# A two-layer hybrid decoder trunk on one core: the order in which VectorE and ScalarE work through a gated unit

**Trace summary.** How to read it: one execution, slowest core, us unless ns; L and a number is a source line. 1 busy time by engine, 2 the same in 40 slices (tenths; PEclk the granted TensorE clock), 3 DMA queues, 4 the chain that set the end, 5 groups by cost and what they waited for, 6 DMA issues and landing times.

```text
span 933.5 us, 12971 instructions
## 1 busy us (share of the span) xinstructions
PE 918.5 (98%) x4203; PEld 758.1 (81%) x4203; DVE 732.1 (78%) x1286; ACT 440.6 (47%) x615; POOL 27.2 (3%) x55
## 2 busy tenths in 40 slices
PE   7999999999999999999999999999999999999996
PEld 6788888788888888888888888888878888888885
DVE  5988888768756988888889888887676689888884
ACT  6453444456444444435365353444575463444432
POOL 1000000000000000000000000000411000000000
PEclk9999999999999999999999999999999999999999
DMA  8765665448624665656457565664350187565622
GB/s 267 231 214 191 188 217 179 153 144 291 225 96 157 209 216 179 204 179 197 149 172 246 178 196 191 188 216 136 136 180 5 47 283 230 184 219 178 200 94 70
DMA packets 122101, 168.83 MB, mean 181 GB/s; under 512 B 8588, under 2 KB 98772, under 8 KB 122068
## 3 DMA queue, kind: packets, MB, share of 16 engines
q1 hardware_dynamic: 121936, 168.35, 56.2%
q10 hardware_dynamic: 132, 0.04, 0.0%
HBM read 167.31 MB, written 1.05 MB: 180 GB/s over the span
## 4 chain that ended last, share of the span: by engine, by line
PE 87%; DVE 5%; DMA 3%; ACT 2%; issue 2%; POOL 0%; SPq 0%; DVEq 0%; POOLq 0%; ACTq 0%
PE acc L1115 28%; PE proj L1099 18%; PE proj L1101 18%; PE proj L1100 18%; DVE scratch L783 2%; DVE in_lo L711 2%; DMA raw_out<-in_w_ff_out 1%; DVE out_lo L718 1%; PE tp L1150 1%; ACT in_hi L424 1%; DMA raw_in<-in_w_ff_in 1%; PE tp L1163 1%; DMA raw_in<-in_attn_w_qkv 1%; PE proj L1291 1%; PE acc L1317 1%
## 5 line engine op out<-in xcount | busy, mean ns | idle before, releaser
L1099 PE MATMUL proj<-in_hi,xT_hi 128*128 128x512 f32 x848 | 332.2, 392 | 0.9 <-DVE gated L774 0.6
L1101 PE MATMUL proj<-in_hi,xT_lo 128*128 128x512 f32 x848 | 330.1, 389 | 0.0
L1100 PE MATMUL proj<-in_lo,xT_hi 128*128 128x512 f32 x848 | 330.0, 389 | 0.0
L711 DVE TENSOR_TENSOR in_lo<-raw_in,in_hi 128x1024 fp32r<-128x1024 f32 x212 | 251.1, 1224 | 41.5 <-ACT in_hi L424 41.0
L424 ACT ACTIVATE in_hi<-raw_in 128x1024 fp32r<-128x1024 f32 x212 | 212.8, 1050 | 16.9 <-PE proj L1101 6.0
L468 ACT ACTIVATE gated<-proj,rstd 128x256 f32<-128x256 f32 x88 | 41.7, 474 | 337.1 <-PE proj L1101 337.0
L783 DVE STREAM_TRANSPOSE scratch<-gated 32x128 f32<-32x128 f32 x640 | 193.5, 302 | 8.3
L1099 PEld LDWEIGHTS proj<-in_hi,xT_hi 128*128 128x128 f32 x848 | 159.2, 188 | 36.0 <-issue 1.3
L1101 PEld LDWEIGHTS proj<-in_hi,xT_lo 128*128 128x128 f32 x848 | 159.2, 188 | 33.1
L1100 PEld LDWEIGHTS proj<-in_lo,xT_hi 128*128 128x128 f32 x848 | 159.3, 188 | 32.4
L718 DVE TENSOR_TENSOR out_lo<-raw_out,out_hi 128x1024 fp32r<-128x1024 f32 x96 | 113.7, 1222 | 13.2 <-ACT out_hi L432 11.9
(11 more groups left out here) (105 smaller groups left out, 442.5 us busy)
## 6 DMA issues: line engine op xcount, KB each, us to landing
raw_in<-in_w_ff_in SPq DMA_DIRECT2D x352, 256.0 KB
raw_out<-in_w_ff_out SPq DMA_DIRECT2D x88, 512.0 KB, 4.2
raw_in<-in_conv_w_in SPq DMA_DIRECT2D x24, 512.0 KB
raw_in<-in_attn_w_qkv SPq DMA_DIRECT2D x12, 512.0 KB
raw_out<-in_conv_w_out SPq DMA_DIRECT2D x8, 512.0 KB, 5.5
raw_out<-in_attn_w_o SPq DMA_DIRECT2D x8, 512.0 KB, 3.7
x<-in_x SPq DMA_DIRECT2D x2, 512.0 KB, 4.8
scratch<-in_ln_final SPq DMA_DIRECT2D x1, 512.0 KB, 4.3
```

The lines of the kernel that those rows point to most:

```text
L711: dve.tensor_tensor(in_lo[:, slot, 2 * q:2 * q + 2, :], raw_in[:, 2 * q:2 * q + 2, :], in_hi[:, slot, 2 * q:2 * q + 2, :].bitcast(F32), AL ...
L1099: pe.matmul(proj[t][:, :], x_hi, in_hi[:, slot, k, :], start=(k == 0), stop=False)
L1100: pe.matmul(proj[t][:, :], x_hi, in_lo[:, slot, k, :], start=False, stop=False)
L1101: last = pe.matmul(proj[t][:, :], x_lo, in_hi[:, slot, k, :], start=False, stop=(k == KD - 1))
```

**Old kernel.**

| what | before |
|---|---|
| median of 3 runs | 935.6 us |
| profiled execution, its own time | 935.29 us |
| its span in the trace | 933.5 us |
| TensorE (PE) matmul busy | 918.5 us, 98% |
| VectorE (DVE) busy | 732.1 us, 78% |
| ScalarE (ACT) busy | 440.6 us, 47% |
| granted TensorE clock, all 40 slices | 9 tenths or more |
| VectorE transposes, line 783, 640 of them | 193.5 us busy, 302 ns each |
| VectorE `out_lo`, line 718, 96 of them | 113.7 us busy, 1222 ns each |
| share of the chain that ended last: PE, DVE, DMA, ACT | 87%, 5%, 3%, 2% |

**Reference program.**

```python
D_MODEL, SEQ, DEPTH, D_FF = 1024, 256, 2, 2816

def swiglu(x, w_in, w_out):
    gate, up = jnp.split(x @ w_in, 2, axis=-1)
    return (jax.nn.silu(gate) * up) @ w_out

for i in range(DEPTH):
    x = x + 0.5 * swiglu(rmsnorm(x, ln_ff1[i]), w_ff1_in[i], w_ff1_out[i])
    x = x + mixer(rmsnorm(x, ln_mix[i]))
    x = x + 0.5 * swiglu(rmsnorm(x, ln_ff2[i]), w_ff2_in[i], w_ff2_out[i])
out = rmsnorm(x, ln_final)
```

**Change tried.** In the middle units VectorE makes the two parts of `out_lo` (`split_out`) ahead of the sixteen transposes (`move_hidden`) and no longer behind them. ScalarE's `hidden_hi` comes ahead of the unit's first silu, and VectorE's `hidden_lo` ahead of the first `hidden`; both act on the unit before. The last two changes are also made in the last unit of each stage. No instruction is added or removed.

```diff
@@ ScalarE, a middle unit
                     def middle(j, par):
+                        hidden_hi(f, j - 1, (c + par + 1) % 2)
                         silu(c + j, u + j, 0)
-                        hidden_hi(f, j - 1, (c + par + 1) % 2)
                         split_in(u + j + 1, (u + par + 1) % 2, (0, 1, 2))
                         silu(c + j, u + j, 1)
                         split_in(u + j + 1, (u + par + 1) % 2, (3,))
@@ ScalarE, the last unit
                     j = NJ - 1
+                    hidden_hi(f, j - 1, (c + j - 1) % 2)
                     silu(c + j, u + j, 0)
-                    hidden_hi(f, j - 1, (c + j - 1) % 2)
                     split_out(o + j, (o + j) % 2)
@@ VectorE, a middle unit
                     def middle(j, par):
+                        hidden_lo(c + j - 1, (c + par + 1) % 2)
                         hidden(c + j, 0, (hT_moved, (NJ - 1) * f + j))
-                        hidden_lo(c + j - 1, (c + par + 1) % 2)
                         split_in(u + j + 1, (u + par + 1) % 2, (0, 1, 2))
                         hidden(c + j, 1)
                         split_in(u + j + 1, (u + par + 1) % 2, (3,))
+                        split_out(o + j, (o + par) % 2)
                         move_hidden(c + j)
-                        split_out(o + j, (o + par) % 2)
@@ VectorE, the last unit
                     j = NJ - 1
+                    hidden_lo(c + j - 1, (c + j - 1) % 2)
                     hidden(c + j, 0, (hT_moved, (NJ - 1) * f + j))
-                    hidden_lo(c + j - 1, (c + j - 1) % 2)
                     split_out(o + j, (o + j) % 2)
```

**Forecast.** The prediction took TensorE to bound the gated stages, so only waits could be taken back: 935.6 - 0.7 (stage ends) - 0.4 (first stage's start) = 934.5, and 934.7 us with part lost to following waits, range 933.8 to 935.6 us.

**After the run.** New time over old: 0.9976, so close to no change.

The changed kernel takes 933.49 us (median of 12 runs, 932.93 to 935.09), and the kernel before, beside it, 935.74 us (12 runs). The ratio is 0.9976 with a 95% interval of 0.9968 to 0.9984: 2.25 us less, and clear of no change.

A forecast was written before the change was run, and what follows sets the result against it.

The forecast's parts named there:

- no middle unit would get shorter: Middle units of gated stages: TensorE bounds them at 16.32 us, 72 matmuls at 0.227 us, so the change cannot shorten one.
- the transposes' wait at the stage ends would go, by the earlier last down load: Stage end: last down load some 5 us earlier, so TensorE's transposes no longer wait for VectorE's last hidden tile.
- this wait was worth 0.7 us: Stage ends: TensorE's wait for VectorE's last hidden tile, 0.7 us, was expected to go.
- all waits the change touches come to 1.8 us: Whole span: TensorE's waits that the change touches, 0.7 + 0.6 + 0.5 = 1.8 us, all it could take back.
- the first stage's wait for the low half of the tile would shrink by 0.4 us: Start of first stage: low half now ahead of a gate, so most of the 0.5 us wait goes, 0.4 us counted.
- 0.2 us would be lost again to waits that follow: After the sum of 934.5 us: waits that follow may take back part of the gain, so 934.7 us is forecast.
- the 0.6 us wait for a gated tile at the start would stay: TensorE's 0.6 us wait for a gated tile: counted as staying, so not in the gain.
- a gate behind the halves could push the low projection weights past TensorE: Middle units, 2.7 us margin: a tenth of a us lost in each of 40 gives 939 us; slower has chance 0.06.

The follow-up runs named there:

- The halves alone: Halves of the transposed tile ahead of the next gate on ScalarE and VectorE, splits still behind the transposes, against the kernel before: 935.05 us against 935.75, ratio 0.9993.

**Why the prediction was wrong.**

The main cause of the gain: in the kernel before, TensorE's transposes of the last hidden tile of a stage waited, in the three gated stages that have a successor, for VectorE, which made that tile behind late down-weight splits and the next stage's first split. The change makes the tenth unit's splits 5 us sooner within the unit, so the last down load goes out sooner and VectorE is free in time. With VectorE's splits ahead of its transposes and nothing else changed the kernel took 933.98 us against 935.75, with the splits moved in the tenth unit alone 934.01 us, and with the order of the splits as before, but the last hidden tile made ahead of the next stage's first split, 934.00 us. So about 1.75 of the 2.25 us come from there, with intervals of some 0.8 us to either side.

- **That no middle unit would get shorter**: right. Units start 16.32 us apart before and after, and moving the splits in all middle units gave no more (1.77 us less) than moving them in the tenth alone (1.74 us less).
- **That the transposes' wait at the stage ends would go, by the earlier last down load**: the mechanism was right. All these spacings fall to the pace.
- **That this wait was worth 0.7 us**: wrong, and this is the step that failed. The forecast took the row of idle time for the delay. A matmul stands in the trace with 0.39 us but the next one starts 0.227 us later (the pace), so each such stop hides about 0.16 us in the overlap: a spacing of the starts 0.76 us over the pace was listed as 0.59 us idle, one of 0.32 us as 0.16, and one of 0.22 us was not listed at all. The three together were 1.30 us in that execution. In a second profile of the same kernel they were 1.72 us, and the one execution that was read was also a short one (935.29 us, under the median of 935.74).
- **That all waits the change touches come to 1.8 us, which it could at most take back**: wrong for the same reason. 0.6 us of it was a wait that the change does not touch (below), so the rows had 1.2 us for the rest. By spacing the stops that the change acts on were 1.97 us (1.30 at the stage ends, 0.67 at the start of the first stage) in that execution and 2.39 us in the second profile (1.72 and 0.67), or 2.80 with 0.41 us at the start of the last stage. Of the 0.67 us, 0.28 stayed, so what was taken back is 1.69 us by the first profile and 2.11 by the second, without the last stage; the medians have 2.25.
- **That the first stage's wait for the low half of the tile would shrink by 0.4 us**: right. The step from the last projection to the first down matmul fell from 0.90 to 0.51 us, and to 0.50 us with only the halves of the tile moved. The start of the last stage was not in the sum. There the stop was 0 and 0.41 us in the two profiles before and 0.15 and 0 us after, so what the change gains there is not shown. The halves alone took 0.70 us off the median, with an interval that reaches no change (0.9984 to 1.0002); that they gain is shown by the traces, not by the times.
- **That 0.2 us would be lost again to waits that follow**: open. The convolution's late down weights held TensorE up by 0.40 and 0.13 us over the pace in the two profiles after and not at all in the two before, but their load is not part of the change, and its landing varies. The forecast gain was 0.9 us and the measured one 2.25. Of the 1.35 us between them, 0.2 is this allowance and 0.6 to 1.0 the wait at the stage ends (1.30 or 1.72 less 0.7); the remaining 0.1 to 0.5 us is not placed.
- **That the 0.6 us wait for a gated tile at the start would stay**: right as to the change. In the first profile after it was not listed, but in the second it stands again with 0.5 us. It lies ahead of everything that was moved, and it hangs on when the first loads land: the last piece of the first unit's weights let ScalarE begin at 11.83 us in the first profile after and at 12.44 us in the first before.
- **That a gate behind the halves could push the low projection weights past TensorE**: this did not happen in any of the middle units (36 of them, nine a stage, and not 40). Their margin to the end of the down product is 2.7 us, before as after.

The Trainium skill, in "Perfetto Trace Analysis", section "Tensor Engine Instruction (MATMUL, LD_WEIGHTS)", says that the profiler works out the end of a TensorE instruction from its size and a delay for SBUF, and does not observe it. This case's trace fits that, though it cannot prove it: matmuls are recorded with 0.39 us each and start 0.227 us apart. Either way the idle time listed behind one is short by the overlap, and a delay is read from the starts.

**What to carry to other kernels.**

On a pipelined engine price a stop by the spacing of the starts against the pace, not by the idle time that a wait row gives; with stops this short the row was off by a fifth to the whole. Where a loop is bound by one engine to the hundredth of a us, look for what a reordering is worth at the ends of the stages: which operation the bound engine waits for there, and what stands ahead of it in its own engine's queue. Then move that one operation: exchanging two operations at the stage end gave as much (934.00 us) as moving the splits in every middle unit (933.98 us).

**What the runs showed that was not expected.**

Stops that the change does not touch move by some tenths of a us from one execution to the next. In the first profile of after the second unit's first matmul started at 22.57 us, before at 23.17 us, though nothing ahead of it was changed, so 0.60 us of that pair's difference is no work of the change; the wait for the convolution's late down weights was 0.40 us over the pace in one execution of after and 0.13 in the other. So one pair of profiles differs by 1.70 us (935.29 less 933.59) where the medians differ by 2.25 us and a second pair by 2.53 us; terms of half a us need more than one profile of a kernel.
